# The casts of k and v read the SBUF copy, and the PSUM bank is given up behind that copy

## The edit

The casts of v and k read the stage buffer in SBUF in place of the PSUM bank. For that, DVE waits for its own copy before the cast of v. The bank of the pair is free once the copy (`stgc`) is done, no longer once the cast of k (`kcast`) is. Whoever writes the stage buffer again waits, beside the store, for the last cast that reads it; on DVE that cast has gone before in any case.

```diff
@@ inproj
-        use.end = [("kcast", kv)]
+        use.end = [("stgc", kv)]
@@ act_program, step "skv"
             if "war" in d:
                 act.wait_ge(S[f"stg{s.slot}"], d["war"].v[f"stg{s.slot}"])
+                last = d["war"].d["c"]
+                if "kcast" in last.v:
+                    act.wait_ge(S["kcast"], last.v["kcast"])
@@ dve_program, step "kv"
             if "war" in d:
                 dve.wait_ge(S[f"stg{s.slot}"], d["war"].v[f"stg{s.slot}"])
+                last = d["war"].d["c"]
+                if "kcast" in last.v:
+                    dve.wait_ge(S["kcast"], last.v["kcast"])
             dve.tensor_copy(out=M.stage[s.slot], in_=bv).then_inc(S["stgc"], 1)
+            dve.wait_ge(S["stgc"], s.v["stgc"])
             if "vr" in d:
                 dve.wait_ge(S["av"], d["vr"].v["av"])
-            dve.tensor_copy(out=M.v[s.h % 2][s.tb][:, pair, :], in_=bv[:, :, 128:256]).then_inc(S["vcast"], 1)
+            dve.tensor_copy(out=M.v[s.h % 2][s.tb][:, pair, :], in_=M.stage[s.slot][:, :, 128:256]).then_inc(S["vcast"], 1)
             if "kr" in d:
                 dve.wait_ge(S["ktr"], d["kr"].v["ktr"])
-            dve.tensor_copy(out=M.kbf[:, pair, :], in_=bv[:, :, 0:128]).then_inc(S["kcast"], 1)
+            dve.tensor_copy(out=M.kbf[:, pair, :], in_=M.stage[s.slot][:, :, 0:128]).then_inc(S["kcast"], 1)
```

## The program it belongs to

```python
def project(h, w_in, pos):
    p = jnp.einsum('btd,de->bte', h, w_in)          # 2048 -> 8192
    q_sb, k_sb, v_sb, gate_sb, q_r, k_r, v_r, gate_r = jnp.split(p, splits, axis=-1)
    ...

def stick_breaking_block(q, k, v, q_start):
    z = jnp.einsum('bqhd,bkhd->bhqk', q, k) * (HEAD_DIM ** -0.5)
    strict = (k_pos[None, :] < q_pos[:, None])[None, None]
    log_beta = jax.nn.log_sigmoid(z)
    log_keep = jnp.where(strict, jax.nn.log_sigmoid(-z), 0.0)
    later = lax.cumsum(log_keep, axis=3, reverse=True) - log_keep
    a = jnp.where(strict, jnp.exp(log_beta + later), 0.0)
    return jnp.einsum('bhqk,bkhd->bqhd', a.astype(v.dtype), v)

# ... retention in chunks, head norm * silu(gate), output projection, residual
    kp_l.append(k_sb)      # returned: the new key rows
    vp_l.append(v_sb)      # returned: the new value rows
```

## The kernel as it stood

| | |
|---|---|
| measured times, two runs | 3511.09 and 3970.92 us (median 3741.01) |
| time of the profiled execution | 3508.12 us |
| span of its slowest core | 3506.6 us (all cores: 3477.5 to 3506.6) |
| granted TensorE clock, mean of each core | 0.965 to 0.971 |
| TensorE busy (PE) | 3137.0 us, 89% |
| ScalarE busy (ACT) | 1688.6 us, 48% |
| VectorE busy (DVE) | 1559.9 us, 44% |
| copy of the pair, L1404 | 128 times, 88.3 us, 690 ns each |
| cast of v, L1407, and of k, L1410 | 128 times each, 53.0 us each, 414 ns each |
| chain that ended last | PE 68%, issue 8%, ACT 8%, DMA 6%, DVE 5% |

### Profiler output for the unedited kernel

One profiled execution on the slowest core, in us unless ns is written; L12 is line 12 of the kernel. 1 busy time (PEld: TensorE's weight loads), 2 busy tenths in 40 slices (PEclk: granted clock), 3 DMA queues, 4 the chain that ended last, 5 costly groups with the idle time before them and its releaser, 6 DMA issues.

```text
span 3506.6 us, 78822 instructions; the slowest of 8 cores (3477.5 to 3506.6 us)
## 1 busy us (share of the span) xinstructions
PE 3137.0 (89%) x20706; PEld 1845.4 (53%) x21056; DVE 1559.9 (44%) x4221; ACT 1688.6 (48%) x3416; POOL 816.5 (23%) x1384
## 2 busy tenths in 40 slices
PE   4799989899999899878999999999999899997998
PEld 3555555555555555534446565656555556553443
DVE  3544544444454444443434445444445444544222
ACT  4655545445555555544434555454545454554222
POOL 0021212122122212122331212131213122312233
PEclk8899999999999999979999999999999999998899
DMA  7523232323231323137765242424242425213554
GB/s 170 136 53 78 56 74 59 70 52 82 54 79 44 83 55 76 35 76 253 240 196 129 44 90 48 90 49 94 44 92 46 92 46 105 52 49 75 170 186 141
DMA packets 195039, 321.16 MB, mean 92 GB/s; under 512 B 88576, under 2 KB 137216, under 8 KB 177792
## 3 DMA queue, kind: packets, MB, share of 16 engines
q0 software_dynamic: 33280, 117.45, 18.8%
q1 hardware_dynamic: 161344, 198.65, 18.6%
HBM read 345.14 MB, written 88.34 MB: 124 GB/s over the span
## 4 chain that ended last, share of the span: by engine, by line
PE 68%; issue 8%; ACT 8%; DMA 6%; DVE 5%; POOL 1%; another core or an unknown queue 1%; DVEq 1%; ACTq 1%; SPq 0%; POOLq 0%
PE pb L1072 15%; PE pb L1126 15%; PE pb L1215 12%; PE pb L1067 11%; PE pb L1087 3%; PE pb L1096 3%; PE pb L1100 2%; DMA rt<-rope 2%; PE pb L1110 2%; ACT e L1275 2%; DMA uc<-kvc 1%; ACT tg L1261 1%; ACT a L1287 1%; ACT tg L1259 1%; DMA xa<-xp 1%
## 5 line engine op out<-in xcount | busy, mean ns | idle before, releaser
L1275 ACT ACTIVATE e<-pb 128x512 f32<-128x512 f32 (+3 forms) x640 | 340.5, 532 | 1079.5 <-PE pb L1090 486.7
L1126 PE MATMUL pb<-w,hT 128*128 128x384 bf16 (+1 forms) x4224 | 781.9, 332 | 62.0 <-DVE kbf L1410 22.3
L1072 PE MATMUL pb<-hT,w 128*128 128x512 bf16 (+1 forms) x3482 | 721.0, 353 | 7.3 <-issue 2.5
L1126 PEld LDWEIGHTS pb<-w,hT 128*128 128x128 bf16 (+1 forms) x4224 | 403.2, 99 | 338.9 <-issue 99.7
L1067 PE MATMUL pb<-w,hT 128*128 128x256 bf16 x4096 | 504.2, 279 | 23.5 <-DMA w<-w_in 12.9
L1072 PEld LDWEIGHTS pb<-hT,w 128*128 128x128 bf16 x3584 | 312.9, 98 | 325.6 <-issue 7.2
L1215 PE MATMUL pb<-w,yl 128*128 128x512 bf16 (+1 forms) x2068 | 468.5, 385 | 2.3
L1067 PEld LDWEIGHTS pb<-w,hT 128*128 128x128 bf16 x4096 | 405.6, 100 | 108.2 <-issue 29.2
L1281 ACT ACTIVATE sp<-e 128x512 bf16<-128x512 f32 (+3 forms) x640 | 362.0, 566 | 138.9 <-ACT e L1275 99.4
L1587 POOL TENSOR_TENSOR qk<-ra 128x128 bf16<-128x128 f32 (+1 forms) x264 | 148.0, 561 | 1180.9 <-DVE ra L1479 1138.1
L1215 PEld LDWEIGHTS pb<-w,yl 128*128 128x128 bf16 (+1 forms) x2112 | 208.8, 100 | 249.0 <-issue 14.7
(11 more groups left out here) (134 smaller groups left out, 3755.5 us busy)
## 6 DMA issues: line engine op xcount, KB each, us to landing
w<-w_in POOLq DMA_DIRECT2D x128, 512.0 KB, 11.6
xa<-xp SPq DMA_DIRECT2D x32, 1024.0 KB, 8.0
kvp<-stage SPq DMA_DIRECT2D x128, 256.0 KB, 3.3
uc<-kvc POOLq DMA_DIRECT2D x32, 1024.0 KB, 11.8
xe<-xp SPq DMA_DIRECT2D x32, 1024.0 KB, 5.9
yp<-xe SPq DMA_DIRECT2D x32, 1024.0 KB, 5.5
rt<-rope SPq DMA_DIRECT2D x264, 64.0 KB, 2.3
yd<-yb SPq DMA_DIRECT2D x128, 128.0 KB, 2.0
```

The source lines that it names most:

```text
L1072: i = pe.matmul(bk[:, 0:n], lhsT=wt[:, dc, ci * 128:(ci + 1) * 128], rhs=M.hT[:, dc, t0:t0 + n], start=st, stop=sp)
L1126: i = pe.matmul(M.pb[u.b][0:n, 0:384], lhsT=M.hT[:, dc, t0:t0 + n], rhs=wt[:, dc, 0:384], start=dc == 0, stop=dc == NDC - 1)
L1275: act.activation(out=e[:, c0:512], in_=M.pb[u.b][:, c0:512], func=AF.Exp).then_inc(S["ex"], 1)
```

## Measured

The kernel needs nearly the same time, 0.37% less.

The changed kernel takes 0.9963 of the time before (95% interval 0.9946 to 0.9980): the median is 3499.34 us against 3513.69 us, and the ratio on 3513.69 us is 13 us (7 to 19 us by the interval). The profiled execution has a span of 3493.9 us on its slowest core (3474.9 to 3493.9). The granted clock is 0.968 to 0.970 on its cores, where it was 0.965 to 0.971 before, so the clock is nearly that of before; what small difference there is stands further down.

What follows compares the result with a forecast made beforehand. TensorE, busy for 89% of the span, was taken to bound the kernel: 3508 - 15 (earlier bank release) + 3 (added on DVE) = 3496 us, 8 times in 10 between 3474 and 3522 us; within 2% with 0.93.

Steps and rivals of the forecast that it cites:

- giving it up behind the copy: PSUM bank of the k and v pair: free 0.67 us earlier, so TensorE's waits shrink, counted as 15 us back.
- Some waits met another close behind: TensorE's bank waits: of 20 us coming back, some will meet another wait close behind, so 15 us are counted.
- the three groups of waits that it counted: TensorE idle ending on the last cast, lines taking a bank without reading k: 30 waits, 33.7 us, 1.12 us each.
- The casts from SBUF: Casts on DVE reading SBUF in place of PSUM: between 0.21 and 0.41 us each, against 0.41 us now.
- the wait of the cast on the copy and the overlap lost: v cast on DVE: 0.25 us waiting for the copy, plus 0.08 us overlap lost; 0.33 us together.
- The cast k: Cast that TensorE's transposes want: ready between 0.1 us earlier and 0.3 us later, with what stands behind on DVE.
- DVE's time falls mostly into its idle time: DVE, busy for 44%: most of the added delay falls into idle time, leaving 3 us against over 128 pairs.
- The way to the other side that the prediction named: 0.33 us reaches TensorE's path at most of 128 pairs, casts no shorter: 42 us less the 15, about 3535 us.
- the price of all that is added: Added wait, lost overlap and SBUF casts on DVE: 3 us against the change over 128 pairs.

## Afterwards

### Why the prediction was right, and which of its terms were off

The prediction was 3496 us, a small gain inside 2%; measured were 3499.34 us and a ratio of 0.9963, 13 us.

**The main cause: the bank is given up 0.66 us sooner after the copy begins.** The prediction said that TensorE stands still for the PSUM bank of a pair of k and v, which DVE held for a copy and two casts, and that giving it up behind the copy takes 0.67 us off each such wait, 15 us in sum. This is the cause. With the casts as in the changed kernel and only the bank held to the cast of k again, the ratio to before was 1.0011 in place of 0.9962: the early release is worth 0.0049 x 3514 = 17 us, and without it nothing is gained. In the trace, the group that takes the bank starts 0.83 us after the copy begins, and before 1.49 us; TensorE's wait in front of it fell from 1.14 to 0.55 us, 0.59 us, since the copy begins 0.07 us later than before.

**Some waits met another close behind.** The prediction took 20 us as the most, 0.67 us on 30 waits, and counted 15. In the three groups of waits that it counted (matmuls of retention and of the head norm that take the pair's bank) the time fell from 33.7 to 17.7 us, so 16 us came off, and 3.7 us came back as longer waits of the retention projections for a gate's copy, queued behind the pair on DVE (2.8 to 6.5 us). The bank's release moved, but DVE's queue did not. Another 2.7 us came back as waits for ScalarE's squares in front of the head norm (18.4 to 21.1 us, mean of the cores). All listed waits of TensorE fell by 7 to 8 us (315.3 to 306.9 and 308.5 us), not by 13. Part of the rest may be the clock: its granted mean over the cores was 0.9684 in the changed kernel and 0.9672 in the kernel before beside it, which is 4 us of the span at most. That the shorter waits raised it is not shown, and the rest stays open.

**The casts from SBUF.** The estimate was 0.21 to 0.41 us each; they took 0.29 us. The prediction counted 0.33 us for the wait of the cast on the copy and the overlap lost. The cast of v started 0.61 us after the copy began before, and starts 0.86 us after it now (medians of all pairs), so the sum of the two is 0.25 us. The shorter casts give 0.25 us back, and the pair is as long on DVE as before, 1.27 us to the next operation. The cast k was said to be ready between 0.1 us earlier and 0.3 us later; it is ready 0.02 us later (1.37 us after the copy begins, 1.35 us before, means of all pairs).

**The step that was argued wrongly: that DVE's time falls mostly into its idle time.** DVE is busy for 44%, and the prediction let almost everything on it pass as free. With the bank given up early and the casts made 0.13 us longer each, DVE worked (54.4 + 53.5) - (37.7 + 37.0) = 33 us more in the span, and the kernel took 10 us more, though the waits for the bank stayed at 17 us. With the bank held, the same casts cost 13 us. About a third of what is added to DVE at this place reaches the end. That the sum was not spoiled is luck: the prediction allowed casts of 0.21 to 0.41 us and gave the whole range the same 3 us. At 0.29 us the casts' gain and the wait's cost cancel on DVE. At 0.42 us, just past the other end, the change brought only 0.0010, 4 us, in place of 13 us, and with the bank held as well the kernel was 17 us slower than before. The way to the other side that the prediction named, 42 us if the wait and lost overlap reach the end at most pairs with casts no shorter, was real, but came to these 17 us. How the 10 us come about is known only in part: the waits that the profile lists grew by 3.5 us (mean of the cores, 311.2 us against 307.7 us in two executions of the changed kernel), and the granted clock was 0.9677 against 0.9684, 2 to 3 us of the span at most.

**A cost that was not counted: one more wait in front of the copy.** The prediction called 3 us the price of all that is added; the kernel with the short casts and the bank held to the cast of k, which has that price without the gain, took 4 us more than before (0.3 to 8 us). A part of it is the wait for the last cast of k, which the change puts between the wait for the matmuls and the copy. The semaphore that it waits for (the counter by which one step tells another that it is done) has long been up, and yet, where DVE was idle, the copy starts 0.24 us after the last matmul in place of 0.17 us. With the bank held and this wait put ahead of that for the matmuls, the copy started at 0.17 us again, and TensorE's listed waits fell from 320.4 to 316.4 us (315.3 us in the kernel before; two executions of one kernel differ by 1.6 us in this sum). Its time was taken once only, so what this is worth in time is not shown, and the changed kernel itself was not run with the wait moved.

### What to carry to other kernels

Where the engine that sets the pace waits for a buffer, look at which reader gives it up, and let the one operation that must read it be the last: the others can read its copy, if the copy is made anyway and the casts get short enough in SBUF to pay for the wait on it. The block on the other engine may then stay as long as it was; its end matters less than its first release. Count an engine at 44% as free only after a look at what is queued behind the place, and put waits that are surely met ahead of the one that will be last.

### What the runs showed of the hardware that was not expected

- A wait whose semaphore is up already was not free on DVE, which stood idle: between the wait for the matmuls and the copy it put 0.07 us (idle 3.00 us against 2.93 us before the same copy), and ahead of the wait for the matmuls nothing (2.93 us).
- DVE's wait for its own result cost the cast 0.25 us of start against the overlapped start (0.86 against 0.61 us after the start of a copy of 0.69 us), 0.17 us of it idle.
- 33 us of added DVE work, on an engine that is busy for 44%, cost 10 us of time, with no more waiting at the bank (17.1 us).
